# Diagonal 32x32 blocks of the gated delta heads: from round trips through memory to VectorE block transposes

**Profile.** The page is one execution under the profiler, slowest core; times in us unless marked ns, Lnnn a source line. Parts: engine busy times, 40 slices in busy tenths (PEclk is TensorE's granted clock), DMA queues, the critical chain, the costliest instruction groups (busy, mean ns, idle before and its releaser), DMA issues. The chain is left out here.

```text
span 1775.2 us, 20794 instructions; the slowest of 8 cores (1762.4 to 1775.2 us)
## 1 busy us (share of the span) xinstructions
PE 1416.2 (80%) x7888; PEld 1209.7 (68%) x7888; DVE 914.6 (52%) x1634; ACT 514.9 (29%) x1016; POOL 714.7 (40%) x685
## 2 busy tenths in 40 slices
PE   4989967876699659535786868588799999797997
PEld 4979967776699626324676757466789899574443
DVE  5088996788899578632565644233222122523101
ACT  2022121221121316434554533233233333223101
POOL 5135533322356064167858560184455555100000
PEclk9689989988899869767898988589899999799899
DMA  6013332112222340113222120234233332194580
GB/s 211 24 57 93 115 119 78 58 57 76 80 78 90 95 157 1 37 41 81 54 50 49 34 50 4 111 140 154 74 140 122 129 130 95 47 309 179 199 285 12
DMA packets 121702, 173.72 MB, mean 98 GB/s; under 512 B 49387, under 2 KB 104811, under 8 KB 110339
## 3 DMA queue, kind: packets, MB, share of 16 engines
q1 hardware_dynamic: 74515, 148.54, 25.7%
q10 hardware_dynamic: 47088, 23.86, 4.8%
HBM read 149.44 MB, written 22.94 MB: 97 GB/s over the span
## 5 line engine op out<-in xcount | busy, mean ns | idle before, releaser
L561 DVE SCALAR_TENSOR_TENSOR in_cacc<-in_cbuf,in_cw,in_cacc 128x128 f32<-128x128 f32 (+1 forms) x664 | 342.7, 589 | 1.4
L109 PE MATMUL ps<-in_xh,in_wh 128*128 128x388 f32 (+1 forms) x704 | 237.2, 337 | 31.7 <-POOL in_wl L306 15.3
L1932 POOL TENSOR_TENSOR l_wl<-l_raw,l_wh 128x2048 fp32r<-128x2048 f32 x40 | 184.7, 4620 | 156.0 <-ACT l_wh L2071 156.0
L110 PE MATMUL ps<-in_xl,in_wh 128*128 128x388 f32 (+1 forms) x704 | 232.9, 331 | 0.0
L111 PE MATMUL ps<-in_xh,in_wl 128*128 128x388 f32 (+1 forms) x704 | 232.3, 330 | 0.0
L318 POOL TENSOR_TENSOR in_wh<-in_raw,ones 128x2048 fp32r<-128x2048 f32 (+1 forms) x26 | 95.8, 3684 | 333.4 <-PE ps L111 333.3
L109 PEld LDWEIGHTS ps<-in_xh,in_wh 128*128 128x128 f32 x704 | 136.4, 194 | 33.5 <-POOL in_wl L306 15.3
L2177 DVE TENSOR_TENSOR xown<-xown_t 128x384 f32<-128x384 f32 x32 | 46.8, 1464 | 194.8 <-ACT xown_t L2101 194.7
L110 PEld LDWEIGHTS ps<-in_xl,in_wh 128*128 128x128 f32 x704 | 137.1, 195 | 0.0
L111 PEld LDWEIGHTS ps<-in_xh,in_wl 128*128 128x128 f32 x704 | 136.5, 194 | 0.0
L320 POOL TENSOR_TENSOR in_wl<-in_raw,in_wh 128x2048 fp32r<-128x2048 f32 (+1 forms) x26 | 119.8, 4607 | 2.0
(11 more groups left out here) (328 smaller groups left out, 3166.1 us busy)
## 6 DMA issues: line engine op xcount, KB each, us to landing
l_raw<-arg_w SPq DMA_DIRECT2D x32, 1024.0 KB, 5.0
l_w<-arg_w SPq DMA_DIRECT2D x16, 2048.0 KB, 8.9
in_raw<-arg_w_in SPq DMA_DIRECT2D x26, 1024.0 KB, 5.1
scr<-in_tok ACTq DMA_DIRECT2D x26, 512.0 KB, 3.2
l_raw<-arg_w_out SPq DMA_DIRECT2D x8, 1024.0 KB, 6.8
xt<-scr SPq DMA_DIRECT2D x11, 512.0 KB, 5.4
xown<-scr SPq DMA_DIRECT2D x8, 512.0 KB, 5.5
l_w<-arg_w_q SPq DMA_DIRECT2D x2, 2048.0 KB, 14.9
```

Source lines behind the costliest of these rows:

```text
L109: pe.matmul(out, wh, xh, start=first, stop=False)
L110: pe.matmul(out, wh, xl, start=False, stop=False)
L561: ins = dve.scalar_tensor_tensor(out=out, in0=src, scalar=weight(v, j), in1=out, op0=ALU.mult, op1=ALU.add)
L1932: pool.tensor_tensor(wl[:, n % SPLITS], raw[:, n % RAW], wh[:, n % SPLITS].bitcast(F32), ALU.subtract).then_inc(s_wl, 1)
```

**Old kernel.**

| what | value |
|---|---|
| time, median of 3 runs | 1781.84 us (1779.39 to 1838.27) |
| profiled execution: span of the slowest core (5) | 1775.2 us (all cores 1762.4 to 1775.2) |
| busy over the span: PE, DVE, ACT, POOL | 1416.2, 914.6, 514.9, 714.7 us |
| gated delta phase in the trace, about | 731 to 1134 us |
| busy in that phase (403 us): PE, DVE, ACT, POOL | 273.16, 196.29, 168.75, 213.96 us |
| granted TensorE clock in 731 to 836, 836 to 918, 918 to 993, 993 to 1066, 1066 to 1134 us | 0.68, 0.87, 0.91, 0.87, 0.73 of full speed |

**Computes.**

```python
def gated_delta_scan(q, k, v, g, beta):
    ...
    lower = jnp.where(strict, jnp.einsum('nbhid,nbhjd->nbhij', k_beta, kc) * decay, 0.0)
    eye = jnp.eye(cq, dtype=lower.dtype)
    t_inv = lax.linalg.triangular_solve(lower + eye, jnp.broadcast_to(eye, lower.shape), left_side=True, lower=True, unit_diagonal=True)
    u = t_inv @ v_beta
    w = t_inv @ (k_beta * jnp.exp(g_cs)[..., None])
    qk = jnp.einsum('nbhid,nbhjd->nbhij', qc, kc) * decay
    ...
    def step(state, inp):
        u_i, w_i, qk_i, q_i, k_i, l_i = inp
        v_new = u_i - w_i @ state
        o_i = q_i @ state + qk_i @ v_new
        state = state * l_i[..., None, None] + jnp.swapaxes(k_i, -1, -2) @ v_new
        return state, o_i
    ...
def even_mixer(x, w_in, ...):
    ...
    o = gated_delta_scan(q, k, v, g[:, :, 0], beta[:, :, 0]) + seq_flip(gated_delta_scan(seq_flip(q), ...))
    y_b_grp = (rms_norm(o, gdn_norm_w) * jax.nn.silu(gate.astype(f32).reshape(hshape))).reshape(bsz, s, GDN_INNER)
    return jnp.concatenate([y_a, y_b_grp], axis=-1).astype(x.dtype) @ w_out
```

**Patch.** The 32x32 blocks are gathered in a tile `diagonal` with 16 slots per partition (11 used, the rest zero). For the eight forward units a VectorE block transpose per 32 partitions writes the slot transposed; the three backward units are copied by ScalarE. Then one VectorE block transpose with a strided view of `diagonal` lays one block on each partition of `low`. After the substitution one block transpose brings `inv` back into `xs`, with rows on partitions. The two tensors in memory and their transfers, and the TensorE transposes `rows`, are gone; GpSimd's operations run on 128 partitions instead of 88.

```diff
...
-    ROWS = U * NB
+    SLOTS = B // 2
...
-        diagonal = mem["xown_t"][:, 0:U * B].rearrange("p (u k) -> p u k", u=U)
+        diagonal = mem["xown_t"][:, 0:SLOTS * B].rearrange("p (u k) -> p u k", u=SLOTS)
...
-        low = sb("low", [2 * ROWS, 2, B, B])
+        low = sb("low", [P, 2, B, B])
...
-        xs = sb("xs", [P, 2, U, 2, HB])
+        xs = sb("xs", [P, B, SLOTS])
...
-        inv, tmp, inv0 = sb("inv", [2 * ROWS, 2, B, HB]), sb("tmp", [2 * ROWS, B, HB]), sb("inv0", [2 * ROWS, B, HB])
+        inv, tmp, inv0 = sb("inv", [P, 2, B, HB]), sb("tmp", [P, B, HB]), sb("inv0", [P, B, HB])
...
-        s_pnf = sem("pnf")
+        s_nfo = sem("diagonal_fwd")
...
-        s_lo = sem("lo")
-        s_li = sem("li")
+        s_low = sem("low_done")
...
-        s_go = sem("go")
-        s_xi = sem("xi")
+        s_xs = sem("xs_done")
...
-        low_d, inv_d = A["low"], A["inv"]
...
-        def row_bank(h, g):
-            return 2 if g == 0 else (NQ * h + 1) % 2
...
-                def store_inverses(h):
-                    sp.wait_ge(s_ln, (h + 1) * LN)
-                    sp.sem_inc(s_sp, 1)
-                    if h > 0:
-                        sp.wait_ge(s_xi, h * 16)
-                        sp.sem_inc(s_sp, 1)
-                    for half in range(2):
-                        sp.dma_start(inv_d[:, :, :, half, :].rearrange("x b r m -> (x b) r m"),
-                                     inv[ROWS * half:ROWS * (half + 1), h % 2, :, :]).then_inc(s_go, 16)
-                def load_inverses(h):
-                    if h > 1:
-                        sp.wait_ge(s_x, (h - 1) * NB)
-                    sp.wait_ge(s_go, h * 32 + 32)
-                    sp.dma_start(xs[:, h % 2].rearrange("p u s m -> p u (s m)"),
-                                 inv_d[:, :, :, :, :].rearrange("x b r s m -> (b r) x (s m)")).then_inc(s_xi, 16)
...
-                        if hp > 0:
-                            store_inverses(hp - 1)
-                            load_inverses(hp - 1)
-                    elif hf == GDN_H - 2:
-                        store_inverses(GDN_H - 1)
-                        load_inverses(GDN_H - 1)
...
             def _(pool):
...
+                pool.memset(diagonal[:, U:, :], 0.0)
...
-                one = mem["ones"][0:2 * ROWS, 0:1].unsqueeze(1).broadcast_to([2 * ROWS, B, HB])
+                one = mem["ones"][:, 0:1].unsqueeze(1).broadcast_to([P, B, HB])
                 def substitute(h):
...
-                    pool.wait_ge(s_li, h * 32 + 32)
+                    pool.wait_ge(s_low, h + 1)
...
-                        pool.wait_ge(s_go, (h - 1) * 32)
+                        pool.wait_ge(s_xs, h - 1)
...
-                        rows, shape = slice(k + 1, B), [2 * ROWS, B - 1 - k, w]
+                        rows, shape = slice(k + 1, B), [P, B - 1 - k, w]
...
-                            pool.tensor_tensor(tmp[:, rows, 0:w], low[:, q, rows, k:k + 1].broadcast_to(shape),
+                            pool.tensor_tensor(tmp[:, rows, 0:w], low[:, q, k, rows].unsqueeze(2).broadcast_to(shape),
...
-                            pe.wait_ge(s_nf, 3 * h)
...
-                    def rows(g):
-                        if g == 0:
-                            pe.wait_ge(s_km, h * 3 + 3)
-                        else:
-                            pe.wait_ge(s_exp, NQ * h + 2)
-                        pe.wait_ge(s_nt, NQ * h + g + 1)
-                        for k in range(4):
-                            last = pe.transpose(ps[:, row_bank(h, g), k * P:(k + 1) * P], nt[:, rn_, 4 * g + k, :], ident[:, :])
-                        last.then_inc(s_pnf, 1)
...
-                            (9, between, 0), (10, between, 1), (13, between, 2), (13, rows, 0), (15, rows, 1)]
+                            (9, between, 0), (10, between, 1), (13, between, 2)]
...
-                    def diagonal_out(g):
-                        if g == 0 and h > 0:
-                            act.wait_ge(s_lo, h * 16)
-                        if g < 2:
-                            act.wait_ge(s_pnf, h * 2 + g + 1)
-                            src, units = ps[:, row_bank(h, g), :].rearrange("p (t i) -> p t i", t=4), slice(4 * g, 4 * g + 4)
-                        else:
-                            act.wait_ge(s_nt, NQ * h + NQ)
-                            src, units = nt[:, h % NTS, NT:, :], slice(NT, U)
+                    def diagonal_out():
+                        if h > 0:
+                            act.wait_ge(s_low, h)
+                        act.wait_ge(s_nt, NQ * h + NQ)
...
-                            last = act.activation(diagonal[q, units, :], src[q, :, q], ACT.Copy)
+                            last = act.activation(diagonal[q, NT:U, :], nt[q, h % NTS, NT:, q], ACT.Copy)
...
-                    def store_blocks():
-                        if h > 0:
-                            act.wait_ge(s_li, h * 32)
-                        act.wait_ge(s_nf, 3 * h + 3)
-                        act.dma_start(low_d[:, :, :, :].rearrange("x b r k -> (b r) x k"), diagonal).then_inc(s_lo, 16)
-                    def load_blocks():
-                        act.wait_ge(s_lo, h * 16 + 16)
-                        if h > 1:
-                            act.wait_ge(s_ln, (h - 1) * LN)
-                        for half in range(2):
-                            act.dma_start(low[ROWS * half:ROWS * (half + 1), h % 2, :, :],
-                                          low_d[:, :, :, :].rearrange("x b r k -> (x b) r k")).then_inc(s_li, 16)
...
-                            (14, exps, 2), (14, diagonal_out, 0), (15, diagonal_out, 1), (16, diagonal_out, 2),
-                            (17, store_blocks), (20, load_blocks)]
+                            (14, exps, 2), (16, diagonal_out)]
...
-                            act.wait_ge(s_xi, h * 16 + 16)
+                            act.wait_ge(s_xs, h + 1)
...
-                        act.activation(x[q, :, b * B:(b + 1) * B].rearrange("p u (m s) -> p u s m", s=2),
-                                       xs[q, h % 2], ACT.Copy).then_inc(s_x, 1)
+                        act.activation(x[q, :, b * B:(b + 1) * B], xs[q].rearrange("p c u -> p u c")[:, 0:U, :], ACT.Copy
+                                       ).then_inc(s_x, 1)
...
+                    def forward_blocks():
+                        if h > 0:
+                            dve.wait_ge(s_low, h)
+                        dve.wait_ge(s_nt, NQ * h + 2)
+                        for b in range(NB):
+                            q = slice(b * B, (b + 1) * B)
+                            last = dve.transpose(diagonal[q, 0:NT, :], nt[q, rn_, 0:NT, q])
+                        last.then_inc(s_nfo, 1)
+                    def to_blocks():
+                        dve.wait_ge(s_nfo, h + 1)
+                        dve.wait_ge(s_nf, h + 1)
+                        if h > 1:
+                            dve.wait_ge(s_ln, (h - 1) * LN)
+                        dve.transpose(low[:, h % 2].rearrange("p k (s u) -> p k s u", s=2),
+                                      diagonal[:, :, :].rearrange("p u k -> p k u").unsqueeze(2).broadcast_to([P, B, 2, SLOTS])
+                                      ).then_inc(s_low, 1)
...
-                            (11, decayed, 0), (12, decayed, 1), (15, decayed, 2)]
+                            (11, decayed, 0), (12, decayed, 1), (13, forward_blocks), (15, decayed, 2), (17, to_blocks)]
                 def finish(h):
...
+                    def from_blocks():
+                        dve.wait_ge(s_ln, (h + 1) * LN)
+                        if h > 0:
+                            dve.wait_ge(s_x, h * NB)
+                        dve.transpose(xs[:, :, :].rearrange("p (m s) u -> p m (s u)", s=2),
+                                      inv[:, h % 2].rearrange("p r m -> p m r")).then_inc(s_xs, 1)
...
-                    return [(2, off_diagonal), (12, u5, 0), (13, u5, 1), (14, u5, 2), (16, t5, 0), (17, t5, 1)]
+                    return [(0, from_blocks), (2, off_diagonal), (12, u5, 0), (13, u5, 1), (14, u5, 2), (16, t5, 0), (17, t5, 1)]
...
-        for name, shape in (("scr", (S, SCR_COLS)), ("scr_t", (2 * SSD_G * P, WIN)),
-                            ("low", (NT + NW, 4, 32, 32)), ("inv", (NT + NW, 4, 32, 2, 16))):
+        for name, shape in (("scr", (S, SCR_COLS)), ("scr_t", (2 * SSD_G * P, WIN))):
...
-    unit = np.zeros((2, 4 * (NT + NW), 32, 16), np.float32)
+    unit = np.zeros((P // 32, 2, 16, 32, 16), np.float32)
...
-        unit[r % 2, :, r, r // 2] = 1
-    out["inv0"] = unit.reshape(-1, 32, 16)
+        unit[:, r % 2, :, r, r // 2] = 1
+    out["inv0"] = unit.reshape(P, 32, 16)
...
```

**Effect.** New time over old: 1.0061, so slower.

The changed kernel took 1791.92 us in the median against 1780.57 us: a ratio of 1.0061, 95% interval [1.0038, 1.0085]. It is a little slower, by about 11 us, where 50 us less was forecast. (Times here are medians of all executions, while ratios leave out those in which the cores of one die ran at a lower clock, and compare with the kernel before on the same chip.)

What follows compares the result with a forecast made beforehand. GpSimd's substitution, 31.4 us per head, was to become the limit. Savings of 40.0 us waits, 9.7 before the first head and 9.0 after the last, 58.7 at most, less about 9, gave 1732 us, 8 in 10 between 1712 and 1757.

Steps and rivals of the forecast that it cites:

- the trips: Gated delta stage: data's way to GpSimd's forward substitution and back, both on the head loop; savings claimed 9.7 and 9.0 us.
- The two ways: Gated delta stage: paths to and from GpSimd's substitution, forecast to shorten by 9.7 us going and 9.0 us returning.
- the loop from one substitution to the next but one: Gated delta stage: a substitution starts only after the one two heads earlier returns; claimed to fall from 47.9 to 29.2 us.
- GpSimd's 31.4 us per head: Gated delta stage: eight substitutions take 251 us without waits; claimed to become the limit once the loop is 29.2 us.
- its 40.0 us of waits: Gated delta stage: GpSimd's waits for loaded blocks, 71.8 us less 31.8 before head 0; claimed to vanish.
- Forward: Ready decayed matrix to GpSimd's start: 12.5 us, to become copies of 1.2 plus a transpose of about 1.5; saved 9.7.
- Back: Head 0's substitution end to its placing: 9.75 us, to become about 0.75 for 512 elements; saved 9.0.
- The rival that the prediction named: VectorE block transposes cost ten times the estimate, some 20 us per head; loop near 48, about 1785 us; no separate chance.
- It took off 9 us: Deducted from the 58.7 us maximum saving for a thin 2 us margin and VectorE's queue waiting for GpSimd at stage start.

**Why the prediction was wrong.**

**The main cause.** The change made the stage of the in-order queues longer, and that stage, not the trips and not GpSimd, sets the pace. Take the time from one placing to the next; the placing is ScalarE's copy of a head's inverses into `x`, which opens the finishing of that head. In a stage that waits for no inverse the kernel before took 36.3 to 36.7 us, and the changed one 45.0. The transposes that write the substitution's input stand in VectorE's queue ahead of two subtractions (u5 and t5) for which TensorE waits. TensorE's waits for t5 rose from 5.1 to 18.3 us in all, those for u5, which were none, to 11.2, and its granted clock in a stage fell from 0.88 to 0.77. The two ways became short as forecast and the first head was placed 15.9 us earlier; from head 2 to head 6 the kernel before needs 155.9 us and the changed one 177.9, which eats the lead and more.

What shows it: with the very same operations and all forward transposes moved behind t5, the kernel took 1768.5 us (0.9911 of the time before, against 1.0061 for the change as it was made); with only the last one moved, 1773.3 us. With VectorE's order untouched and 48 useless transposes per stage added on TensorE, the clock rose to 0.96 and the time fell to 1771.3 us: work was added and the kernel became faster by about 1.3%.

**The step that failed.** The prediction let the loop from one substitution to the next but one fall from 47.9 to 29.2 us, set that below GpSimd's 31.4 us per head, and concluded that GpSimd becomes the limit and its 40.0 us of waits vanish. It compared two limits and left out the third, the stage itself. A head's inverses came back quickly, but VectorE and ScalarE reached them only when the stage before was worked off: head 2's inverses were ready at 854.7 us and placed at 864.3, with both engines still in that stage, in part waiting for TensorE. The loop measured 41.4 us, and GpSimd still waits 47.4 us behind the first head. The stages of 36.3 and 36.7 us stood in the trace of before, from heads 2 and 4 on; with them as the limit in place of 31.4, four stages save only about 10 us (155.9 - 4 x 36.5). With all six block transposes of a head left out altogether the kernel still took 1765.9 us and placed heads 39 to 41 us apart, so the forecast 1732 us could not be had by short trips.

**The terms.** Forward: 3.3 us measured from the ready matrix to GpSimd, where 2.7 was estimated, against 12.5 before (the saving of 9.7 us that was set down should have been 9.8 by its own terms). Back: head 0's placing starts 1.2 us after its substitution ends, against 9.75. The large transpose took 1.9 us, the return one 1.05, estimated at 1.5 and 0.75. So the removal was priced nearly right. The rival that the prediction named, transposes ten times dearer, at some 20 us of VectorE per head and 1785 us in all, did not come about: all six take 4.7 us per head. It had nearly the right time for another reason. GpSimd's work on 128 partitions instead of 88 is hardly a part either: its substitution operations are busy 216.4 us in all, against 212.0.

**What the prediction did not price.** It took off 9 us for VectorE's queue waiting for GpSimd at the start of a stage; that wait came only for the first two heads (16.3 us in all). The queue cost lay elsewhere, in the middle of the stage. The four transposes of 32 partitions, 1.8 us per head, stand in no term of the sum, and they are what u5 stands behind. The Trainium skill, page "PSUM — Partial Sum Buffer", section "Engine vs sequencer instructions", says that VectorE's and ScalarE's queues are strictly first in, first out; the trace agrees, since the subtraction t5 starts at 940.9, right behind the transpose of 939.1, though the products that it needs had ended by 937.4. Also unpriced was the placing, which now reads with a stride of 64 bytes: 3.25 us per head instead of 2.10. With the return transpose writing the stride instead, the placing took 2.03 us and the kernel 1775.5 us (0.9962). The Trainium skill, page "SBUF — State Buffer", section "Door 1: The DMA port swizzle", says that accesses that cross to a new 16-byte line each time pay a penalty; these operations agree, with 799 ns against 492.

**What stays open.** How the 8.7 us of a stage split between waiting in the queue, the clock and the placing is not settled to the microsecond, because every run moved the clock too. With neighbouring reads in the placing the stage is 2.8 us shorter, of which the placing is 1.2; the rest is there by the stage's first exponential and goes with a clock that stays at 2.4 GHz through its start. When a wait brings the clock down is open as well: in the stage shown above it fell right behind a wait of 1.95 us, and with neighbouring reads a wait as long left it up, and it fell only in the next one, of 3.88 us. The stages of 36.3 and 36.7 us of the kernel before themselves open with 5 us at a granted clock of 0.50, so how short a stage can become was not measured. A kernel with the transposes moved, TensorE kept busy and the placing reading neighbours, all three together, was not run. The 3.9 us that the profiled execution loses behind the phase were not followed.

**What to carry to other kernels.**

When a software pipeline of in-order queues is paced by a loop through a slow engine, measure the length of a stage that does not wait for that loop, and take it as a limit of its own: no shortening of the loop goes below it. Work that replaces a transfer is paid for by place more than by duration: put it in an engine's queue behind what the other engines wait for, and look at what is behind it there as well. Before giving up on such a change, move it by a slot; here one slot number was worth 1.4%.

**What the runs showed of the hardware.**

TensorE's clock made a small wait dear. In the changed kernel's stage its granted clock fell from 1.00 to 0.50 about a microsecond after a wait of 1.95 us, and stayed there from 936.7 to 953.4 us, where the same 16 products took 1.94 us instead of 1.11; with the last transpose moved it fell in the same way behind a single wait of 2.00 us. 48 transposes of the identity into a bank that nobody reads held it at 0.96 of full speed, and the stage lost 3.8 us. VectorE's block transposes of 4-byte elements, with strided and broadcast operands, cost about one and a half times its plain operations of the same size: 1.9 us for 128x1024, where a product took 1.2, and 1.05 us for 128x512, where the subtraction u5 took 0.69; 32x256 took 0.44 us. GpSimd's short operations cost about as much on 128 partitions as on 88: 27.1 us per head against 26.5.
